# Mask of the prompt's scores by a TensorE product; spatial operations spread among the heads; one PSUM bank for each pair of heads

### What does this kernel compute?

```python
# prompt attention, by blocks of 128 queries
s = (q_nope @ k_nope.T + q_pe @ k_pe.T) * ATTN_SCALE
p = softmax(where(k_pos <= q_pos, s, NEG_INF))
o = p @ v
# spatial branch: v is layer-normed, 128 tokens to a chunk, 4 groups of columns
s = einsum('gts,bcsgd->bctgd', tril(w_s), v) + b_s
y_cm = gelu(u) * s
```

### What does the change do?

The identity and the mask are copied to fp32r tiles by GpSimd, and a product of the two starts each head's accumulation in PSUM. VectorE takes the maxima from PSUM, ScalarE the exponentials from PSUM, and ScalarE frees the bank of scores. The three spatial operations of VectorE and the split of y2 are put at places among the heads. The outputs of the four pairs of heads have the banks 4 to 7, one each; their copies come at the end. The first pages are loaded before the wait for the spatial branch.

```diff
-BANK_USES = [36, 36, 35, 35, 13, 18, 16, 8]
+BANK_USES = [36, 36, 35, 35, 12, 17, 17, 9]
...
-            sp.wait_ge(sgu_y.sem, sgu_y.at(l, 1))
             of = pages_at(0)
             for c in range(NCH):
                 load_tpages(l, 0, c, of)
+            sp.wait_ge(sgu_y.sem, sgu_y.at(l, 1))
             sequence(l, 1)
...
                 nc.gpsimd.tensor_copy(qpz[rows].rearrange("p (j r) t -> p r j t", r=4)[:, r], qpe[rows])
+            pool.drain()
+            nc.gpsimd.tensor_copy(ident_r[:], cst("ident"))
+            pool.drain()
+            nc.gpsimd.tensor_copy(mask_r[:], cst("mask"))
             pool.drain().then_inc(qpz_ready.sem, 1)
...
                 pe.wait_ge(bank_free[b].sem, banks.take(l, b))
+                mm(PS[:, b, 0:384], ident_r[:], mask_r[:], start=True, stop=False)
                 for qt, c0, n in ((0, 0, 128), (1, 128, 256)):
                     t = slice(128 * qt, 128 * qt + 128)
-                    mm(PS[:, b, c0:c0 + n], qz[:, h, t], kT[:, h // 2, 0:n], start=True, stop=False)
-                    last = mm(PS[:, b, c0:c0 + n], qpz[:, h, t], kpe[:, 0:n], start=False, stop=True)
+                    mm(PS[:, b, c0:c0 + n], qz[:, h, t], kT[:, h // 2, 0:n], start=False, stop=False)
+                    last = mm(PS[:, b, c0:c0 + n], qpz[:, h, t], kpe[:, 0:n], start=False, stop=qt == 1)
...
-                ob = 4 + (h // 2) % 2
+                ob = 4 + h // 2
...
-                A(sp_[:, s, 0:128], sp_[:, s, 0:128], ACT.Exp, scale=SCALE, bias=cols[:, 2:3], accum_out=cols[:, 4:5])
-                A(sp_[:, s, 128:384], sp_[:, s, 128:384], ACT.Exp, scale=SCALE, bias=cols[:, 3:4], accum_out=cols[:, 5:6])
+                A(sp_[:, s, 0:128], PS[:, h % 2, 0:128], ACT.Exp, scale=SCALE, bias=cols[:, 2:3], accum_out=cols[:, 4:5])
+                A(sp_[:, s, 128:384], PS[:, h % 2, 128:384], ACT.Exp, scale=SCALE, bias=cols[:, 3:4], accum_out=cols[:, 5:6])
                 act.drain().then_inc(ps_exp.sem, 1)
+                release(h % 2)
...
-                if h == 0:
+                if h == 4:
                     act.wait_ge(sgu_y.sem, sgu_y.at(l, 1))
                     A(y2_hi[:], va[:], ACT.Copy).then_inc(y2h.sem, 1)
-                if h == 2:
-                    act.wait_ge(y2_ready.sem, y2_ready.at(l, 1))
...
-                if h and h % 2 == 0:
-                    pair_hi(h // 2 - 1)
+                if h == 6:
+                    act.wait_ge(y2_ready.sem, y2_ready.at(l, 1))
+                    pair_hi(0)
+                    pair_hi(1)
+            pair_hi(2)
             pair_hi(3)
...
-                V.tensor_tensor(sp_[:, s, :], PS[:, h % 2, 0:384], cst("mask"), ALU.add)
-                release(h % 2)
-                V.tensor_reduce(cols[:, 0:1], sp_[:, s, 0:128], AX.X, ALU.max)
-                V.tensor_reduce(cols[:, 1:2], sp_[:, s, 128:384], AX.X, ALU.max)
+                V.tensor_reduce(cols[:, 0:1], PS[:, h % 2, 0:128], AX.X, ALU.max)
+                V.tensor_reduce(cols[:, 1:2], PS[:, h % 2, 128:384], AX.X, ALU.max)
...
+            normalised(0)
+            spatial_sums(l)
+            masked_max(2)
+            normalised(1)
+            masked_max(3)
+            normalised(2)
+            masked_max(4)
+            spatial_gelu(l)
+            normalised(3)
+            masked_max(5)
+            spatial_gated(l)
+            normalised(4)
+            masked_max(6)
+            dve.wait_ge(wk_ready.sem, wk_ready.at(l, 1))
+            pages_lo(l, 0, 0)
+            normalised(5)
+            masked_max(7)
+            dve.wait_ge(y2h.sem, y2h.at(l, 1))
+            lo(y2_lo[:], va[:], y2_hi[:]).then_inc(y2_ready.sem, 1)
+            normalised(6)
+            normalised(7)
+            for j in range(4):
+                pair_lo(l, j)
...
```

More of the change, by code:

```diff
@@ L138, in build_program @@
     wk_raw = sb("wk_raw", [128, 2, 2, 256], on=st3)
+    under_wkT = ExitStack()
+    ident_r = sb("ident_r", [128, 128], f32r, on=under_wkT)
+    mask_r = sb("mask_r", [128, 384], f32r, on=under_wkT)
+    under_wkT.close()
     wkT = sb("wkT", [128, 4, 256], on=st3)
@@ L142, in build_program @@
     st3 = ExitStack()
-    under_keys = sb("under_keys", [128, 4, T], on=st3)
+    under_keys = sb("under_keys", [128, 512], on=st3)
+    pT = sb("pT", [128, 2, 384], on=st3)
     kT = sb("kT", [128, 4, T], on=st3)
@@ L147, in build_program @@
     vp = sb("vp", [128, 2, H * DV], on=st3)
-    pT = sb("pT", [128, 2, 384], on=st3)
     st3.close()
@@ L1417, in exps @@
                 act.wait_ge(ps_max.sem, ps_max.at(l, h + 1))
-                A(sp_[:, s, 0:128], sp_[:, s, 0:128], ACT.Exp, scale=SCALE, bias=cols[:, 2:3], accum_out=cols[:, 4:5])
-                A(sp_[:, s, 128:384], sp_[:, s, 128:384], ACT.Exp, scale=SCALE, bias=cols[:, 3:4], accum_out=cols[:, 5:6])
+                A(sp_[:, s, 0:128], PS[:, h % 2, 0:128], ACT.Exp, scale=SCALE, bias=cols[:, 2:3], accum_out=cols[:, 4:5])
+                A(sp_[:, s, 128:384], PS[:, h % 2, 128:384], ACT.Exp, scale=SCALE, bias=cols[:, 3:4], accum_out=cols[:, 5:6])
                 act.drain().then_inc(ps_exp.sem, 1)
+                release(h % 2)
             def pair_hi(j):
                 act.wait_ge(ps_pv.sem, ps_pv.at(l, 2 * j + 2))
-                A(y1_hi[:, j, 0:SEQ], PS[:, 4 + j % 2, 0:SEQ], ACT.Copy).then_inc(y1h.sem, 1)
+                A(y1_hi[:, j, 0:SEQ], PS[:, 4 + j, 0:SEQ], ACT.Copy).then_inc(y1h.sem, 1)
             exps(0)
@@ L1853, in spatial_and_attention_inputs, with spatial_sums @@
             release(6)
-        def spatial(l):
-            dve.wait_ge(gth.sem, gth.at(l, 2))
-            V.scalar_tensor_tensor(ua[:], ge[:], 1.0, ua[:], ALU.add, ALU.mult).then_inc(gelu.sem, 1)
+        def spatial_sums(l):
             dve.wait_ge(sgu_mm.sem, sgu_mm.at(l, 4))
@@ L1864, in spatial, with spatial_gelu, spatial_gated @@
                 release(b)
+        def spatial_gelu(l):
+            dve.wait_ge(gth.sem, gth.at(l, 2))
+            V.scalar_tensor_tensor(ua[:], ge[:], 1.0, ua[:], ALU.add, ALU.mult).then_inc(gelu.sem, 1)
+        def spatial_gated(l):
+            dve.drain()
             V.scalar_tensor_tensor(va[:], ua[:], 0.5, va[:], ALU.mult, ALU.mult).then_inc(sgu_y.sem, 1)
@@ L1883, in prompt_attention, with normalised @@
             release(2)
-            spatial(l)
-            for h in range(H):
+            def normalised(h):
                 s, cols = h % 3, pst[:, h % 3, :]
@@ L1891, in prompt_attention @@
                 V.tensor_scalar_mul(sp_[:, s, 128:384], sp_[:, s, 128:384], cols[:, 7:8]).then_inc(ps_prob.sem, 1)
[L1892 to L1902, removed]
+            normalised(0)
[21 more added lines that the diff above has]
+                pair_lo(l, j)
         def pair_lo(l, j):
             dve.wait_ge(y1h.sem, y1h.at(l, j + 1))
-            lo(y1_lo[:, j, 0:SEQ], PS[:, 4 + j % 2, 0:SEQ], y1_hi[:, j, 0:SEQ]).then_inc(y1p.sem, 1)
-            release(4 + j % 2)
+            lo(y1_lo[:, j, 0:SEQ], PS[:, 4 + j, 0:SEQ], y1_hi[:, j, 0:SEQ]).then_inc(y1p.sem, 1)
+            release(4 + j)
         def pages_lo(l, b, c):
```

### Where does the old version spend its time?

One profiled execution on the slowest core, in us unless ns is written; L12 is line 12 of the kernel. 1 busy time (PEld: TensorE's weight loads), 2 busy tenths in 40 slices (PEclk: granted clock), 3 DMA queues, 4 the chain that ended last, 5 costly groups with the idle time before them and its releaser, 6 DMA issues.

```text
span 1695.5 us, 34617 instructions
## 1 busy us (share of the span) xinstructions
PE 1611.2 (95%) x10896; PEld 1537.7 (91%) x10896; DVE 1029.3 (61%) x1557; ACT 941.8 (56%) x1654; POOL 458.9 (27%) x519
## 2 busy tenths in 40 slices
PE   6988999999999989999989889999999999899999
PEld 6876999999999989999978669999999999899999
DVE  5567777778544655554375667777785536555533
ACT  5685777777634444443356957776775343444432
POOL 1123356766620000000012223667666100000000
PEclk9999999999999999999999999999999999999999
DMA  6321365544444434444443123545445444344443
GB/s 225 119 74 50 113 187 151 151 147 141 146 144 136 160 105 149 148 149 156 140 149 120 53 68 117 187 144 156 145 128 173 133 137 150 112 148 148 149 149 118
DMA packets 114227, 232.02 MB, mean 137 GB/s; under 512 B 12849, under 2 KB 78450, under 8 KB 113970
## 3 DMA queue, kind: packets, MB, share of 16 engines
q1 hardware_dynamic: 111890, 222.94, 42.3%
q0 software_dynamic: 2208, 7.51, 1.3%
HBM read 227.93 MB, written 2.46 MB: 136 GB/s over the span
## 4 chain that ended last, share of the span: by engine, by line
PE 74%; ACT 9%; DVE 5%; issue 5%; DVEq 3%; ACTq 3%; POOLq 1%; DMA 0%; POOL 0%
PE PS L712 47%; PE PS L956 18%; ACT L1193 2%; PE PS L989 1%; PE PS L990 1%; PE PS L737 1%; PE PS L951 1%; ACTq L1197 1%; ACT lt_hi L1193 1%; ACT ksqp L1193 1%; DVEq L1720 1%; ACT r_hi L1193 1%; DVE xc L1722 1%; POOLq L653 1%; DVEq L1922 1%
## 5 line engine op out<-in xcount | busy, mean ns | idle before, releaser
L1634 DVE TENSOR_TENSOR w_lo<-raw,w_hi 128x1024 fp32r<-128x1024 f32 x258 | 317.0, 1229 | 287.6 <-ACT w_hi L1193 274.8
L712 PE MATMUL PS<-h_hi,w_hi 128*128 128x320 f32 x1360 | 430.0, 316 | 30.9 <-DVE h_lo L1637 20.8
L712 PE MATMUL PS<-h_lo,w_hi 128*128 128x320 f32 x1360 | 425.0, 312 | 0.0
L712 PE MATMUL PS<-h_hi,w_lo 128*128 128x320 f32 x1360 | 424.8, 312 | 0.0
L1193 ACT ACTIVATE w_hi<-raw 128x1024 fp32r<-128x1024 f32 x258 | 272.1, 1056 | 160.4 <-PE PS L712 134.8
L712 PEld LDWEIGHTS PS<-h_hi,w_hi 128*128 128x128 f32 x1360 | 259.4, 191 | 39.1 <-issue 16.6
L712 PEld LDWEIGHTS PS<-h_lo,w_hi 128*128 128x128 f32 x1360 | 259.8, 191 | 0.5
L712 PEld LDWEIGHTS PS<-h_hi,w_lo 128*128 128x128 f32 x1360 | 259.6, 191 | 0.0
L956 PE MATMUL PS<-comb_hi,lt_hi 128*128 128x288 f32 x1024 | 239.8, 315 | 0.0
L1193 ACT ACTIVATE ksqp<-PS 128x512 f32<-128x512 f32 x256 | 152.7, 596 | 144.8 <-PE PS L956 142.6
L1980 DVE TENSOR_REDUCE kss<-ksqp 128x8 f32<-128x512 f32 x256 | 172.8, 680 | 95.6 <-ACT ksqp L1193 95.2
(11 more groups left out here) (293 smaller groups left out, 2647.7 us busy)
## 6 DMA issues: line engine op xcount, KB each, us to landing
raw<-in_stream SPq DMA_DIRECT2D x258, 512.0 KB, 3.5
tpage<-in_tcache SPq DMA_DIRECT2D x256, 192.0 KB, 2.4
rrow<-in_rcache SPq DMA_DIRECT2D x256, 128.0 KB, 2.6
x<-in_xT SPq DMA_DIRECT2D x2, 640.0 KB, 5.4
sbias<-in_sbias POOLq DMA_DIRECT2D x2, 640.0 KB, 5.6
out_yT<-x SPq DMA_DIRECT2D x4, 320.0 KB, 2.2
const<-in_consts SPq DMA_DIRECT2D x1, 1088.0 KB
wgate<-in_wgate POOLq DMA_DIRECT2D x2, 512.0 KB, 3.8
```

Of the source, the lines that this page charges most:

```text
L712: done = mm(out, w[:, slot, c], a, start=first and n == 0 and m == 0, stop=last and n == len(pairs) - 1 and m == 2)
L1634: V.tensor_tensor(w_lo[:, s, :], raw[:, s, :], f(w_hi[:, s, :]), ALU.subtract).then_inc(lo_done.sem, 1)
```

### What were the times without the change?

| | before |
|---|---|
| median of 3 runs | 1698.06 us (1695.97 to 1698.8) |
| profiled execution, its own time | 1697.11 us |
| its span in the profile | 1695.5 us |
| mean granted TensorE clock | 0.988 |
| TensorE busy | 1611.2 us (95%) |
| VectorE busy | 1029.3 us (61%) |
| ScalarE busy | 941.8 us (56%) |
| GpSimd busy | 458.9 us (27%) |

### What was expected?

TensorE was taken as limiting: 3 us for the hole and 1 us for the clock, less 1.5, 0.5 and 1 us, leave about 1 us a layer, 2 us in two. Predicted 1696 us, between 1691.5 and 1699.5 us.

### Faster or slower?

Run time stayed within half a per cent, down by 0.43%.

The changed kernel took 1690.15 us (median of 6 runs, 1689.26 to 1694.21), the kernel before 1698.30 us (6 runs, 1693.88 to 1698.80): a ratio of 0.9957, 95% interval 0.9944 to 0.9971. The forecast of 1696 us and its range from 1691.5 us miss it.

The account below looks back on a forecast made before the run.

Parts of the forecast that it names:

- the hole of 3 us at head 0: First layer's prompt attention: TensorE's 3.06 us wait for VectorE to normalise head 0 should close almost wholly, counted as 3 us.
- 1 us of clock: Behind the wait at head 0, the slow clock should go with it, counted as a gain of 1 us a layer.
- 0.5 us for waits that remain: Among the heads, about 0.5 us given back where a spatial operation or y2's split exceeds VectorE's slack in a head.
- the five heads that the prediction read as 2.89 us each: After the wait at head 0, from 148.79 to 163.25 us, heads follow every 2.89 us, nearly all TensorE's own work.
- The mask's product: In each head TensorE gets a product of 384 columns, estimated at 0.18 us a head, 1.5 us a layer.
- The wait for bank 7 ahead of the pages: At the end, pages wait for ScalarE's last copy, VectorE's subtraction and two releases: about 1 us given back.
- the strongest way to the slower side: Last two heads: y2's split ahead of head 6's normalisation and late pair copies cost 2 us more a layer, giving 1700 us.

### Why was the prediction wrong?

The mechanism was read rightly in the main, and its size was not: forecast was a gain of 2 us in two layers, measured were 8.2 us, and in a second set of runs 5.5 us.

**The main cause.** VectorE's work between two heads of prompt attention kept TensorE waiting. Waits on VectorE's normalisation fell from 7.0 us (3.07, 1.75, 0.34 and 1.87 us) to 2.5 us (0.23, 0.25 and 2.01 us) in a layer at full clock, and it takes both parts of the change for that. With the mask's addition put back on VectorE the waits were 5.8 us and the kernel 1.8 us faster than before; with the spatial operations put back ahead of head 0 a wait of 2.89 us returned there, and the kernel was as slow as before (ratio 0.9998, 0.9989 to 1.0008). At full clock, from the first product of head 0 to the first product of the cached pages, a layer takes 32.74 us before, 32.57 us with the mask's addition put back and 30.58 us after; with the spatial operations put back no layer ran wholly at full clock, and TensorE's work and waits make an estimate of 33.0 us. The Trainium skill, "TensorE: Matmul & The Clock Gate", section "Architectural detail: the array is 16× 32×32, not 1× 128×128", says that VectorE's queue is strictly first in, first out; the traces agree: in the kernel before, head 0's normalisation stood behind 4.60 us of spatial operations (1.49, 1.49 and 1.62 us), and TensorE waited 3.06 us for it.

**The step that failed** was the size of what is taken away: the hole of 3 us at head 0 and 1 us of clock, less 0.5 us for waits that remain, 3.5 us a layer. The traces show 4.5 us of waits at full clock and about 0.6 us of clock, 5.1 us. Less the 1.34 and 1.03 us that the change costs (below), that is a gain of 2.7 us a layer, where 1 us was forecast. Two waits were missed. One of 1.75 us, put at nothing, stands behind the old place of y2's split, and is gone after the change; in layer 1, which the prediction read, TensorE ran at the lower clock at that place and came so late that only 0.46 us showed. So what the prediction booked there as a loss to the clock was for the most part a wait for VectorE. The other, 1.87 us, stood at the end of the heads, inside the five heads that the prediction read as 2.89 us each, "nearly all of it TensorE's own work": 2.20 of those 14.46 us were waits (1.87 and 0.33 us). This one did not go: after the change 2.01 us stand in its place.

**What was right.** The mask's product was priced at 1.5 us a layer. Without it, in the kernel with the mask's addition put back, TensorE's time from the first product of head 0 to the last transposes but one, waits taken off, was 28.11 − 5.77 = 22.34 us; with it, in the changed kernel, 26.17 − 2.49 = 23.68 us, that is 1.34 us more. The wait for bank 7 ahead of the pages was priced at 1 us; the tail, from those transposes to the first product of the pages, grew from 3.39 to 4.42 us, 1.03 us. The hole at head 0 closed wholly.

**What was half right, and lucky.** The rest of 0.5 us for operations longer than VectorE's slack holds for the spatial ones (0.23 and 0.25 us). For y2's split, named as the strongest way to the slower side with 2 us a layer more, the wait of 2.01 us did come. Against the kernel before it cost almost nothing, as it took the place of the 1.87 us that had been there. That the two nearly cancel is luck: the prediction did not count the 1.87 us, and had 0.5 us for the split and the spatial operations together.

**The clock.** The prediction put 1 us a layer on it. At full clock the heads (up to the last transposes but one) and the tail together take 29.35 + 3.39 = 32.74 us before and 26.16 + 4.42 = 30.58 us after, 2.16 us apart; the means over two traces of each kernel, two layers each, are 2.71 us apart (33.63 and 30.92 us), so 0.55 us a layer is the clock's. That mean is rough: the four layers before lost from 0.0 to 2.6 us to the clock, those after 0.0 to 1.35 us. By the same page of the Trainium skill, section "Terms", a throttled stretch costs its throttled time times the share of the clock that is missing; for a tail of 4.28 us at a mean clock of 0.63 that makes an estimate of 1.58 us. Measured were 0.89 us there, and nothing in the heads at 0.94 (29.41 against 29.35 us), where VectorE was the slower. The measurement decides: the estimate is too high in both places, in the heads because TensorE's waits took up the loss, in the tail for a reason that no run here shows.

**What stays open.** Prompt attention in the two layers accounts for 5.4 us. The medians differ by 8.2 and 5.5 us with intervals that reach down to 4.9 and 4.2 us, so 5.4 us is within both; but both traces of the changed kernel also lose about 2 us at the last page rows in layer 2, where a transfer takes 4.7 us, and their spans are only 2.8 and 4.6 us below those of the kernel before. The profiled executions of the changed kernel were the slowest of their six runs and one of the two slowest. What the others lack was not seen; the mean clock alone doesn't tell it, as three of the first six runs had 0.989 and took 1690.78, 1691.61 and 1694.21 us. Nor was the late split of y2 undone by itself: that the 1.75 us went with it is read from the rows.

### What carries over to other kernels?

Where one engine feeds another head by head, look for a wait at every head, in a layer at full clock, before naming the limiting engine: here a mean time per head hid 2.20 us of waits, and a slowed clock hid most of one of 1.75 us. Moving a long operation between two heads paid here only once the feeding engine had slack for it (waits of 0.96 to 1.25 us without the relief, 0.25 us at most with it), so look for that slack first. An operation moved to the engine that seems limiting can be paid for by the waits that it ends: the mask's product cost TensorE 1.34 us a layer and cut its waits from 5.77 to 2.49 us.

### What did the runs show of the hardware?

The six traces, of two layers each, show prompt attention twelve times; its heads end, and its tail begins, at the last transposes but one. The mean granted clock was 0.94 or 0.89 in the heads in three of the four layers of the kernel before, with a wait of 3.1 us at head 0, and 0.63 to 0.70 in five of the twelve tails, which follow waits of 1.87 to 2.58 us; in the other tails it was 1.00. The same kernel at the same place fell in one execution and not in the next. A fall was free where TensorE was about to wait (heads of 29.41 us at 0.94 against 29.35 us at 1.00; at 0.89 it cost 1.77 us) and cost 0.8 to 1.35 us where it was not (tails of 4.21 to 5.77 us for 3.39 to 4.46 us).
